# Row length of the four activation tables of a streamed decoder step: 288 elements instead of 264

## The chip, the cores and the metric

The kernel runs on one core of a Trainium2 chip. The metric is the device time of one execution in microseconds (us); of the kernel before there are three runs, 1912.89 to 1917.61, with a median of 1913.95 us.

## The reference

One inference step of a decoder trunk of two layers, for a prompt of 256 positions and 8 sample positions together. Each layer normalises its input, projects it once for four token mixers that work in parallel (retention, gated delta net, short convolution, pooling), gates and merges their projections, and adds one output projection. What matters here is the size of the projections; the mixers between them are left out.

```python
D_MODEL = 2048; SEQ = 256; DEPTH = 2; DEC_BATCH = 8
BRANCH_WIDTH = D_MODEL // 4
IN_COLS = 14 * BRANCH_WIDTH + 2 * GDN_HEADS + N_BRANCH * D_MODEL
...
def _layer(x, ...):
    h = _rms_norm(x, norm_g)
    z = h @ w_in                                   # (T, 2048) @ (2048, IN_COLS)
    (ret_q, ret_k, ret_v, ret_gate, gdn_qkv, gdn_gate, gdn_a, gdn_b,
     sc_b, sc_c, sc_h, sc_gate, pool_u, pool_gate, merge_logits) = jnp.split(z, idx, axis=-1)
    ...
    ys = jnp.stack([y_ret, y_gdn, y_sc, y_pool], axis=2)
    proj = jnp.einsum('btnc,ncd->btnd', ys, w_branch)
    gates = jax.nn.sigmoid(merge_logits.reshape(Bn, T, N_BRANCH, D_MODEL))
    merged = jnp.sum(gates * proj, axis=2)
    out = x + merged @ w_out
```

All weights are fp32 and are read once per layer.

## The kernel before

The 264 positions (256 of the prompt, 8 samples; `N = 264`) stand in the free dimension, channels on the 128 partitions. An activation of 2048 channels is a table of 16 tiles (`KT = 16`) of 128 x 264.

The weights come as one stream of 1216 units (`UNITS` = 608 for each layer). A unit holds four weight tiles of 128 x 128 (`UK = 4`) for the same 128 output channels and four tiles of the input in a row, so an output tile over 2048 channels takes four units. SyncE loads unit after unit into a ring of four slots, `raw`; ScalarE rounds each to fp32r into `whi` (L641); VectorE subtracts, and the rest goes into `wlo` (L1024). The activations are split the same way: `act_hi` and `act_lo` hold the two parts of the raw normed input, `y_hi` and `y_lo` first those of the input for the retention block, later those of the mixers' outputs and of the merged result.

TensorE's `product` is the only reader of a unit. It goes over the four tiles of the unit; for each it issues three matmuls of 128 x 264 into one PSUM bank, hi tile by high weights, lo tile by high weights, hi tile by low weights:

```python
                for k in range(UK):
                    w_h, w_l = whi[:, slot, k * P:(k + 1) * P], wlo[:, slot, k * P:(k + 1) * P]
                    mm(acc[bank][:, 0:N], w_h, hi[:, k0 + k, :], start=first and k == 0, stop=False)
                    mm(acc[bank][:, 0:N], w_h, lo[:, k0 + k, :], start=False, stop=False)
                    op = mm(acc[bank][:, 0:N], w_l, hi[:, k0 + k, :], start=False, stop=last and k == UK - 1)
                op.then_inc(unit_used, 1)
```

These are lines L1664, L1665 and L1666 of the profile. `op.then_inc(unit_used, 1)` gives the slot back; ScalarE's `split` waits for it, VectorE's `split` waits for ScalarE, and `unit` on TensorE waits for VectorE (`lo_ready`).

The order of the work is written by hand, engine by engine, and semaphores join the engines. In each layer the units run as GDN's input blocks (on act), retention's (on y), short convolution's and pooling's (on act), then the merge: for each of 16 output tiles and three branches four act units for the gate and one y unit for the branch (`units`), the same once more for GDN's branch, and last the output projection (on y). Between units of some blocks stand the mixers' own small matmuls ("side" in the profile). Wherever units follow each other without side work, the 16 tiles of a table are read in order, k = 0 to 15, and then from 0 again, or, in the merge, a group of four y tiles stands between two rounds of 16 act tiles.

In the built program the buffers ahead of the tables are 4,224 bytes of the system's, then `raw`, `whi` and `wlo` of 8,192 bytes a partition each, then `x` of 16,896. A table of 16 x 264 fp32 elements takes 16,896 bytes a partition.

Of the kernel before, what the change touches and what calls it, by code (L numbers as in the profile page):

```python
# [38 lines left out]
F32R = mybir.dt.float32r  # L39
# [6 lines left out]
KT = D_MODEL // P  # L46
BW = D_MODEL // 4
BT = BW // P
T = 256
NS = 8  # L50
N = T + NS
# [5 lines left out]

YT = {SCV: 0, POOL: BT, RET: 2 * BT, GDN: 3 * BT}
GW, SW, PH = 4, 3, 15


GE = GW - 1 + T + NS * GW
# [3 lines left out]
SC = SE - (SW - 1)  # L66


UK = 4
UC = UK * P  # L70
RING = 4
UB = KT // UK
TURN = 4 * UB
# [3 lines left out]

MSTAGE = 4 * MTURN
ROW0, KQ0, LEV0 = 4, 8, 14
QUAD = 32  # L80
SMALL = 5
LEVELS = 7
PLEVELS = LEVELS - 1
# [24 lines left out]
C_ID, C_ONE, C_TRI, C_NEG, C_PACK = 0, P, 2 * P, 3 * P, 4 * P  # L108
C_MASK = C_PACK + QUAD
C_UP = C_MASK + SMALL * QUAD  # L110
C_DM = C_UP + QUAD
C_COS = C_DM + BT * T
# [43 lines left out]
def trunk(nc, w_stream, w_pool, pool_in, x_in, params, consts, ret_in, gdn_in, y_out, y_tok, y_smp, hist_out,  # L156
          p_ret, p_gdn, s_ret, s_gdn):
    with ExitStack() as ctx:
        def sb(name, shape, dt=F32):
            return ctx.enter_context(nc.sbuf_tensor(name, [P] + shape, dt))  # L160
# [15 lines left out]
        wlo = sb("wlo", [RING, UC], F32R)  # L176

        x = sb("x", [KT, N])
        act_hi = sb("act_hi", [KT, N], F32R)
        act_lo = sb("act_lo", [KT, N], F32R)  # L180

        y_hi = sb("y_hi", [KT, N], F32R)
        y_lo = sb("y_lo", [KT, N], F32R)
        wide = sb("wide", [KT, N])
        rqkv = wide[:, 0:3 * BT, :].rearrange("p a n -> p (a n)")
        rq4 = rqkv.rearrange("p (h j n) -> p h j n", j=3, n=N)
# [25 lines left out]
        def late(shape):  # L212
            return shared("late", shape)
# [3 lines left out]
        tri, neg = con[:, C_TRI:C_TRI + P], con[:, C_NEG:C_NEG + P]  # L217
        packed = con[:, C_PACK:C_PACK + QUAD]

# [4 lines left out]

        wab = sb("wab", [(KT - 1) * 2 * BT + QUAD])
        ab = sb("ab", [3 * 2 * BT])
# [28 lines left out]
        attn = late([HC, P])  # L255
        TR = late([2 * HC, QUAD])
        Xs = late([HC, 2 * QUAD])
# [1399 lines left out]
        def _(pe):  # L1657
            mm = nc.tensor.matmul

            def product(bank, slot, hi, lo, k0, first, last):  # L1660
# [7 lines that stand above are left out]
# [18 lines left out]
            for l in range(DEPTH):  # L1686
                def blocks(unit, a, b, free, hi=act_hi, lo=act_lo, ready=None, per_unit=UK):

                    for j in range(a, b):
                        i = j // UB  # L1690
                        if j % UB == 0:
                            pe.wait_ge(bank_free[i % 4], free + BF)
                        if ready and j < UB:
                            pe.wait_ge(ready, l * UB * per_unit + per_unit * (j + 1))
                        unit(j, i % 4, hi, lo, UK * (j % UB), j % UB == 0, j % UB == UB - 1)

# [479 lines left out]
```

## Time and profile before

| | |
|---|---|
| median of three runs | 1913.95 us |
| the profiled execution | 1913.72 us, span 1911.6 us, granted clock 0.999 |
| PE busy | 1895.9 us (99%), 16757 matmuls |
| of them on L1664, L1665, L1666 | 3 x 4864 |
| VectorE, ScalarE, GpSimd busy | 68%, 55%, 8% |
| read from HBM | 341.59 MB, 185 GB/s over the span with what is written |

A matmul's row has a duration of about 283 ns, though the next one starts some 120 ns later: matmuls are pipelined, and their ends are modelled. So the busy time of PE says that PE always has one under way; how fast the stream runs is read from the starts. PEld is the load of the stationary operand, one for each matmul, and overlaps.

### The profile page before, as it was taken

What the parts mean: (1) busy time and instruction counts of PE and PEld (TensorE: products, weight loads), DVE (VectorE), ACT (ScalarE), POOL (GpSimd) and SP (SyncE); (2) the same over time, 40 slices, a digit from 0 to 9 for tenths busy, and PEclk for the clock granted to TensorE, in tenths of its full rate; (3) what the DMA queues carried; (4) which work ended last, traced back from release to release, by engine and by line L of the source; (5) the groups of instructions that cost most, each with busy time, mean ns of one, the idle gap of its engine ahead of it and who ended that gap; (6) DMA issues with size and microseconds to landing.
All of it is one profiled execution on the core that took longest, in us unless ns stands there. A gap on an engine that the chain in (4) does not pass through costs nothing.

```text
span 1911.6 us, 47898 instructions
## 1 busy us (share of the span) xinstructions
PE 1895.9 (99%) x16757; PEld 1870.7 (98%) x16757; DVE 1296.5 (68%) x2454; ACT 1054.1 (55%) x1970; POOL 143.7 (8%) x265
## 2 busy tenths in 40 slices
PE   9999999999999999999999999999999999999998
PEld 8999999999999999999999999999999999999998
DVE  7887666676665665666688776677665665656665
ACT  6556566545555554545555566565455555545554
POOL 1121111001000000000011111100100000000000
PEclk9999999999999999999999999999999999999999
DMA  7655666556665656665566556655566666666665
GB/s 243 187 160 178 208 196 198 186 161 183 196 202 185 189 175 182 175 187 182 180 182 185 163 175 213 230 171 177 173 195 185 208 190 177 179 182 181 174 183 182
DMA packets 186757, 356.39 MB, mean 186 GB/s; under 512 B 21296, under 2 KB 21776, under 8 KB 186608
## 3 DMA queue, kind: packets, MB, share of 16 engines
q1 hardware_dynamic: 178416, 326.04, 56.9%
q0 software_dynamic: 8192, 28.26, 4.7%
q8 instruction: 106, 1.74, 0.4%
q14 instruction: 43, 0.35, 0.1%
HBM read 341.59 MB, written 12.62 MB: 185 GB/s over the span
## 4 chain that ended last, share of the span: by engine, by line
PE 90%; DVE 4%; DMA 2%; ACT 2%; issue 1%; SPq 0%; DVEq 0%; ACTq 0%; POOLq 0%
PE acc L1664 29%; PE acc L1665 28%; PE acc L1666 28%; DMA raw<-w_stream 2%; DVE wlo L1024 1%; ACT whi L641 1%; PE side L1860 0%; DVE share L1105 0%; PE side L1725 0%; DVE share L1367 0%; DMA x<-x_in 0%; PE side L1936 0%; PE side L1904 0%; DMA share<-vrow_out 0%; DVE wide L1047 0%
## 5 line engine op out<-in xcount | busy, mean ns | idle before, releaser
L1024 DVE TENSOR_TENSOR wlo<-raw,whi 128x512 fp32r<-128x512 f32 x1219 | 832.3, 696 | 477.4 <-ACT whi L641 469.0
L641 ACT ACTIVATE whi<-raw 128x512 fp32r<-128x512 f32 x1219 | 753.9, 628 | 630.7 <-PE acc L1666 477.9
L1664 PE MATMUL acc<-act_hi,whi 128*128 128x264 f32 x3328 | 960.5, 289 | 5.1 <-DVE wlo L1024 4.2
L1666 PE MATMUL acc<-act_hi,wlo 128*128 128x264 f32 x3328 | 943.1, 283 | 0.0
L1665 PE MATMUL acc<-act_lo,whi 128*128 128x264 f32 x3328 | 942.6, 283 | 0.0
L1664 PEld LDWEIGHTS acc<-act_hi,whi 128*128 128x128 f32 x3328 | 626.7, 188 | 13.5 <-DVE wlo L1024 8.2
L1665 PEld LDWEIGHTS acc<-act_lo,whi 128*128 128x128 f32 x3328 | 627.5, 189 | 0.8
L1666 PEld LDWEIGHTS acc<-act_hi,wlo 128*128 128x128 f32 x3328 | 624.5, 188 | 0.0
L1664 PE MATMUL acc<-y_hi,whi 128*128 128x264 f32 x1536 | 439.4, 286 | 1.1 <-DVE wlo L1024 1.0
L1665 PE MATMUL acc<-y_lo,whi 128*128 128x264 f32 x1536 | 435.6, 284 | 0.0
L1666 PE MATMUL acc<-y_hi,wlo 128*128 128x264 f32 x1536 | 434.7, 283 | 0.0
L1664 PEld LDWEIGHTS acc<-y_hi,whi 128*128 128x128 f32 x1536 | 289.1, 188 | 3.4 <-issue 2.7
L1665 PEld LDWEIGHTS acc<-y_lo,whi 128*128 128x128 f32 x1536 | 289.2, 188 | 0.3
L1666 PEld LDWEIGHTS acc<-y_hi,wlo 128*128 128x128 f32 x1536 | 288.2, 188 | 0.0
L1408 DVE TENSOR_TENSOR share<-share,acc 128x264 f32<-128x264 f32 x96 | 41.1, 428 | 15.8 <-ACT share L869 8.3
L1410 DVE TENSOR_TENSOR wide<-wide,share 128x264 f32<-128x264 f32 (+1 forms) x96 | 41.6, 433 | 6.2 <-DVE share L1408 2.5
L651 ACT ACTIVATE share<-x 128x264 f32 x32 | 13.6, 425 | 49.7 <-DVEq L1632 49.7
L1105 DVE SCALAR_TENSOR_TENSOR share<-share,par 128x288 f32<-128x288 f32 x72 | 37.5, 520 | 2.0 <-DVE share L1099 1.1
L869 ACT ACTIVATE share<-acc 128x264 f32<-128x264 f32 x96 | 36.3, 378 | 0.2
L1216 DVE RECIPROCAL share<-share 128x264 f32<-128x264 f32 x16 | 28.8, 1798 | 0.0
L1031 DVE TENSOR_TENSOR osq<-osq,share 128x264 f32<-128x264 f32 x31 | 13.4, 434 | 22.5 <-ACT share L651 22.5
L588 POOL DMA_DIRECT2D drow_out<-drow x8 | 4.2, 528 | 300.7 <-ACT drow L879 300.7
(303 smaller groups left out, 1078.8 us busy)
## 6 DMA issues: line engine op xcount, KB each, us to landing
raw<-w_stream SPq DMA_DIRECT2D x1220, 256.0 KB, 2.8
state<-ret_in POOLq DMA_DIRECT2D x8, 512.0 KB, 5.8
share<-vrow_out POOLq DMA_DIRECT2D x8, 512.0 KB, 6.5
s_ret<-state POOLq DMA_DIRECT2D x8, 512.0 KB, 4.7
state<-gdn_in POOLq DMA_DIRECT2D x8, 512.0 KB, 5.2
share<-drow_out POOLq DMA_DIRECT2D x8, 512.0 KB, 5.4
s_gdn<-state POOLq DMA_DIRECT2D x8, 512.0 KB, 4.8
x<-x_in SPq DMA_DIRECT2D x4, 528.0 KB, 6.7
```

Of the source, the lines that this page charges most:

```text
L641: sc.activation(whi[:, s, :], raw[:, s, :], ACT.Copy).then_inc(hi_ready, 1)
L651: sc.activation(squares[:, buf, :], tile_of(x, k), ACT.Square).then_inc(sq_ready, 1)
L869: sc.activation(msig[:, p, :], acc[2 * p][:, 0:N], ACT.Sigmoid).then_inc(bank_free[2 * p], 1)
L1024: ve.tensor_tensor(wlo[:, s, :], raw[:, s, :], whi[:, s, :].bitcast(F32), ALU.subtract).then_inc(lo_ready, 1)
L1031: ve.tensor_tensor(sq_sum[:, :], sq_sum[:, :], squares[:, buf, :], ALU.add).then_inc(sq_added, 1)
L1105: ve.scalar_tensor_tensor(out=gconv[:, j, :], in0=gext[:, j, k:k + GC], scalar=col(par, Q_GCW + (it * 3 + j) * GW + k), in1=gconv[:, j, :] ...
L1216: ve.reciprocal(rn2[:, j, :], rn2[:, j, :]).then_inc(grn_step, 1)
L1408: ve.tensor_tensor(mprod[:, p, :], msig[:, p, :], acc[2 * p + 1][:, 0:N], ALU.mult).then_inc(bank_free[2 * p + 1], 1)
L1410: ve.tensor_tensor(dst, dst, mprod[:, p, :], ALU.add).then_inc(merged_ready, 1)
L1664: mm(acc[bank][:, 0:N], w_h, hi[:, k0 + k, :], start=first and k == 0, stop=False)
L1665: mm(acc[bank][:, 0:N], w_h, lo[:, k0 + k, :], start=False, stop=False)
L1666: op = mm(acc[bank][:, 0:N], w_l, hi[:, k0 + k, :], start=False, stop=last and k == UK - 1)
```

## The change

The four tables are allocated with rows of `ROW = T + QUAD` = 288 elements and used through a view of the first 264 of each row. `QUAD` is defined further up for this, with the same value. A row now takes 1,152 bytes; the other 24 elements are neither written nor read. Each table grows by 1,536 bytes a partition, and what is allocated after them stands up to 6,144 bytes further up. Every engine's instructions and their order stay as they were.

```diff
@@ -57,6 +57,7 @@
 GW, SW, PH = 4, 3, 15
+QUAD = 32
...
@@ -66,6 +67,7 @@
+ROW = T + QUAD
 UK = 4
...
@@ -77,7 +79,6 @@
 ROW0, KQ0, LEV0 = 4, 8, 14
-QUAD = 32
...
@@ -176,11 +177,11 @@
         x = sb("x", [KT, N])
-        act_hi = sb("act_hi", [KT, N], F32R)
-        act_lo = sb("act_lo", [KT, N], F32R)
-
-        y_hi = sb("y_hi", [KT, N], F32R)
-        y_lo = sb("y_lo", [KT, N], F32R)
+        act_hi = sb("act_hi", [KT, ROW], F32R)[:, :, 0:N]
+        act_lo = sb("act_lo", [KT, ROW], F32R)[:, :, 0:N]
+
+        y_hi = sb("y_hi", [KT, ROW], F32R)[:, :, 0:N]
+        y_lo = sb("y_lo", [KT, ROW], F32R)[:, :, 0:N]
```

## Rows read from the trace of the kernel before

**Rows 1.** The page: the chain that ended last, by line, shares of the span.

```profile
PE acc L1664 29%; PE acc L1665 28%; PE acc L1666 28%; DMA raw<-w_stream 2%; DVE wlo L1024 1%; ACT whi L641 1%; PE side L1860 0%; DVE share L1105 0%; PE side L1725 0%; DVE share L1367 0%; DMA x<-x_in 0%; PE side L1936 0%; PE side L1904 0%; DMA share<-vrow_out 0%; DVE wide L1047 0%
```

**Rows 2.** The page's costliest groups: count, busy us, mean ns, idle ahead, releaser.

```profile
L1664 PE MATMUL acc<-act_hi,whi 128*128 128x264 f32 x3328 | 960.5, 289 | 5.1 <-DVE wlo L1024 4.2
...
L1664 PE MATMUL acc<-y_hi,whi 128*128 128x264 f32 x1536 | 439.4, 286 | 1.1 <-DVE wlo L1024 1.0
```

**Rows 3.** Busy time by stretch: inside layer 2's output projection.

```profile
core 0: us, PE busy (x) PEld busy (x) DVE busy (x) ACT busy (x) POOL busy (x), PEclk, DMA share, GB/s
...
1808.00:1900.00 92.00, 92.00 (x762) 91.92 (x761) 57.44 (x100) 51.98 (x100) 0.00 (x0) 1.00 0.60 179
```

**Rows 4.** Groups by line at 1848.70 and 1851.10 us: busy us, ns of one.

```profile
L1665 PE MATMUL acc<-y_lo,whi 128*128 128x264 f32 x1 | 0.3, 278 | 0.0
...
L1664 PE MATMUL acc<-y_hi,whi 128*128 128x264 f32 x1 | 0.3, 290 | 0.0
```

**Rows 5.** Timeline, layer 2's output projection, tiles 0 to 8: start, duration.

```profile
1848.44 0.28 PE L1664 MATMUL acc<-y_hi,whi 128*128 128x264 f32 x1
...
1848.79 0.28 PE L1664 MATMUL acc<-y_hi,whi 128*128 128x264 f32 x1
...
1849.16 0.29 PE L1664 MATMUL acc<-y_hi,whi 128*128 128x264 f32 x1
...
1849.52 0.28 PE L1664 MATMUL acc<-y_hi,whi 128*128 128x264 f32 x1
...
1849.88 0.28 PE L1664 MATMUL acc<-y_hi,whi 128*128 128x264 f32 x1
...
1850.24 0.28 PE L1664 MATMUL acc<-y_hi,whi 128*128 128x264 f32 x1
...
1850.61 0.28 PE L1664 MATMUL acc<-y_hi,whi 128*128 128x264 f32 x1
...
1850.97 0.29 PE L1664 MATMUL acc<-y_hi,whi 128*128 128x264 f32 x1
...
1851.34 0.28 PE L1664 MATMUL acc<-y_hi,whi 128*128 128x264 f32 x1
```

**Rows 6.** Timeline, layer 1's output projection, tiles 0, 1, 4 and 5.

```profile
874.64 0.28 PE L1664 MATMUL acc<-y_hi,whi 128*128 128x264 f32 x1
...
875.00 0.28 PE L1664 MATMUL acc<-y_hi,whi 128*128 128x264 f32 x1
...
876.09 0.28 PE L1664 MATMUL acc<-y_hi,whi 128*128 128x264 f32 x1
...
876.45 0.28 PE L1664 MATMUL acc<-y_hi,whi 128*128 128x264 f32 x1
```

**Rows 7.** A wait (us, times, longest); busy time in the opening, as rows 3.

```profile
ACT whi L641 <- PE acc L1666: 477.9, 642, 2.7
...
0.00:107.00 107.00, 103.25 (x792) 99.55 (x793) 88.97 (x182) 64.62 (x123) 18.44 (x50) 1.00 0.69 208
```

**Rows 8.** By tile, copies of four tiles: ns min/median/max, first and last start.

```profile
L755 ACT ACTIVATE act_hi<-y_hi x8: 1067/1070/1072, 114.6 to 1132.3; - x8
```

**Rows 9.** Timeline, GDN's merge, after act tile 15: y tiles 12 to 15.

```profile
755.48 0.28 PE L1664 MATMUL acc<-y_hi,whi 128*128 128x264 f32 x1
...
755.85 0.28 PE L1664 MATMUL acc<-y_hi,whi 128*128 128x264 f32 x1
...
756.22 0.28 PE L1664 MATMUL acc<-y_hi,whi 128*128 128x264 f32 x1
...
756.58 0.28 PE L1664 MATMUL acc<-y_hi,whi 128*128 128x264 f32 x1
```

**Rows 10.** Timeline, retention block, after side matmuls: y tiles 1 to 3.

```profile
118.22 0.28 PE L1664 MATMUL acc<-y_hi,whi 128*128 128x264 f32 x1
...
118.58 0.29 PE L1664 MATMUL acc<-y_hi,whi 128*128 128x264 f32 x1
...
118.94 0.28 PE L1664 MATMUL acc<-y_hi,whi 128*128 128x264 f32 x1
```

## The prediction

> **What bounds the kernel now.** I read four views. The page's chain comes first [rows 1]: three lines of `product` on PE, L1664, L1665 and L1666, take 29%, 28% and 28% of the span on it, and what comes next, the stream's DMA, 2%. The costliest groups [rows 2] say how often such a line runs: 3328 times on the act tables and 1536 times on the y tables. So the stream is 4864 "tile passes" of three matmuls each: hi tile with the high weights, lo tile with the high weights, hi tile with the low weights. What a tile pass costs, from the start of its first matmul to the start of the next tile's first, sets the time of the kernel.
>
> Next, how tight that is. In layer 2's output projection [rows 3] PE starts 762 matmuls in 92.00 us, 120.7 ns each and 362 ns a tile pass, at a granted clock of 1.00 (2.4 GHz), while VectorE is busy 57 and ScalarE 52 of the 92 us. PE is busy all the while. At that clock 264 columns, one a cycle, would be 110 ns, so some 10 ns of every matmul are something else. The groups by line at two instants [rows 4] show that this something is in the matmul itself: its duration is 278 ns for one and 290 ns for another, with the same shapes, engine and clock.
>
> Last, what it goes with. The starts of L1664 over eight tiles in a row [rows 5] give the tile passes one by one; k is the tile's place in its table. They cost 0.35, 0.37, 0.36, 0.36, 0.36, 0.37, 0.36 and 0.37 us for k = 0 to 7, together 2.90 us, 362.5 ns on average. The 290 ns matmul of [rows 4] is the first of tile 7, the 278 ns one the second of tile 0. In the other layer [rows 6] tiles 0 and 4 cost 0.36 each. The rows are rounded to 10 ns, but tiles 1, 5 and 7 are dear and tiles 0 and 4 cheap: the four readings of these two (0.35 and 0.36, 0.36 and 0.36) average 357.5 ns.
>
> In the program a tile of 264 fp32 elements is 1056 bytes, 32 more than four times 256, and the buffers ahead of the tables add up to 128 bytes past a multiple of 256. So tile k starts at 128 + 32k modulo 256: tiles 0 and 8 at 128, tiles 4 and 12 at 0, tile 7 at 96. The places come round every eight tiles. The two places that all tiles will have afterwards are those of the two tiles that I called cheap.
>
> **What the change does, part by part.** No instruction is added, removed or moved on any engine; the operands' addresses change and nothing else. A tile now takes 1152 bytes, 4.5 times 256, so even tiles start at 128 and odd ones at 0. Each table grows by 1,536 bytes, six times 256, so whatever is allocated behind it keeps its place modulo 256.
>
> The gain: if each tile pass costs what tiles 0 and 4 cost now, 362.5 - 357.5 = 5.0 ns are saved 4864 times, 24.3 us, all of it on PE's path. The rounding leaves 355 to 360 for the cheap tiles, a saving of 7.5 to 2.5 ns and 36.5 to 12.2 us; I take the middle, the mean of the four readings.
>
> What is given back: a faster PE needs its weights earlier. ScalarE waits 477.9 us for L1666 to free a weight slot [rows 7], so the splitting has room nearly everywhere. The opening is the exception: VectorE is busy for 88.97 of the first 107 us and PE only for 103.25 [rows 7]. There I count no gain: 107 us times 5.0 / 362.5 is 1.5 us. Net 24.3 - 1.5 = 22.8 us.
>
> Costed at nothing: instructions that walk several tiles in one pattern now skip 24 elements at each row's end. The longest on ScalarE are the eight copies of four tiles, 1070 ns each [rows 8], 8.6 us in all; were they 10% longer, that would be 0.9 us on an engine with 477.9 us of waits for PE, which hide it. Without that cover it would be those 0.9 us. I exclude a gain, since the same elements are copied.
>
> The profiled execution took 1913.72 us, 2.1 us more than its span, and the median of the runs is 1913.95, so nothing has to be scaled: 1913.7 - 22.8 = 1890.9, say 1891 us.
>
> One rule speaks against all of this. [Rows 4 and 5] show a cost that changes between tiles which all start on a multiple of 32 bytes. The Trainium skill's page "Advanced Engine Details and Errata", section "SBUF Cachelines", gives SBUF lines of 16 bytes and full speed for accesses that stay on a line; by it all tiles would be alike, before and after, and the sum would be 0. The trace does not agree: 278 against 290 ns. The same skill's page "SBUF — State Buffer", section "A bandwidth-pool intuition that's wrong", gives TensorE a second, independent read port for weight loads, so that these could not disturb the stream either; no run here shows what disturbs it.
>
> **Rivals.** *The jump costs more than the place (slower).* Now each tile starts 32 bytes, modulo 256, behind the start of the one before. Afterwards it is 128 bytes each time. The trace has one case of another jump. In GDN's merge [rows 9] the first y tile, 12, lies at 0 as tile 4 does, and follows act tile 15 at 96: a jump of 160 modulo 256. Its pass (from 755.48 us) costs 0.37 us, where tile 4, reached by 32, costs 0.36. Against it: the effect is short, since from 756.22 on the passes are 0.36 again, and 128 is not 160. With 370 ns for every tile, 7.5 ns x 4864 = 36.5 us are added, 1950 us; with half of that 1932 us. This rival decides from 362.5 ns a tile pass upwards.
>
> *It evens out (no change).* Behind side matmuls the same tiles cost something else [rows 10]: tile 1, from 118.22 us, takes 0.36, where [rows 5] have 0.37. Then the cost would belong to a rhythm of loads and matmuls that finds itself anew in any layout, with an average near 362.5 ns. For it: the two units of four tiles in [rows 5] cost 1.44 and 1.46 us, nearly equal whatever their single tiles cost. Against it: tiles 0 and 4 are cheap in both layers. The time is then 1914, within 6 us. The Trainium skill's lines of 16 bytes would give the same, by another mechanism.
>
> *The change does not reach the engine:* if the tables stood elsewhere than the program says, the same 1914. The built program has the addresses as described, so this gets no chance of its own.
>
> **How the numbers follow.** The places 0 and 128 are seen to be cheap under one arrival, and dear under the one other that the rows show. So the forecast gets 0.46, the jump 0.34 and evening out 0.20. The predicted time is the forecast's, 1891 us, with a range of its own from 1877 to 1902. The range that is to hold 8 in 10 takes in the forecast's, evening out, and the nearer half of the jump: 1880 to 1940, with about 1 in 10 left out on each side, the best readings below and the jump at its full price above. A difference under 0.3% (some 6 us) cannot be told from none here; faster by more 0.46, within it 0.20, slower by more 0.34.
>
> **What would show it.** In the output projection of [rows 3], 92 us hold 762 matmuls now; a tile pass of 357.5 ns makes it 772, one of 370 ns 746. The starts of L1664 over eight tiles: 0.35 to 0.36 everywhere for the forecast, 0.37 everywhere or at every second tile for the jump, the old mixture in another order for evening out. The durations of the three lines: no 290 ns any more if the place decides. If the passes get shorter and the time does not, the idle time ahead of L1664 that `wlo` ends (4.2 and 1.0 us in [rows 2]) has grown instead. The prediction is wrong if odd and even tiles, both on the two good places now, cost clearly unlike amounts, or if both cost over 362.5 ns.

## The result, and the profile after

The changed kernel is slower: 1923.25 us (median of five runs, 1921.09 to 1923.99) against 1913.95 (five runs, 1912.89 to 1917.61). The ratio is 1.0038, with a 95% interval of 1.0027 to 1.0048; the two medians by themselves give 1.0049, so the change costs some 7 to 9 us. The prediction said 1891 us and faster. The time lies inside its range of 1880 to 1940, on the side of the rival that was called slower.

The page of the changed kernel, its chain by line and the costliest groups (lines are one further down than before; L1665 is `product`'s first matmul):

```profile
PE acc L1665 29%; PE acc L1666 28%; PE acc L1667 28%; DVE wlo L1025 2%; DMA raw<-w_stream 2%; ACT whi L642 1%; PE side L1861 0%; DVE share L1106 0%; PE side L1726 0%; DMA x<-x_in 0%; DVE state L1286 0%; PE side L1937 0%; PE side L1905 0%; DVE share L1368 0%; DVE wide L1048 0%
...
L1665 PE MATMUL acc<-act_hi,whi 128*128 128x264 f32 x3328 | 962.2, 289 | 4.6 <-DVE wlo L1025 4.0
...
L1665 PE MATMUL acc<-y_hi,whi 128*128 128x264 f32 x1536 | 441.1, 287 | 1.1 <-DVE wlo L1025 1.0
```

The same lines lead with the same shares as in [rows 1], and the idle time ahead of L1665 is no more than in [rows 2]. So PE waits no more than it did. What changed is the pace inside the stream. Busy time by stretch, inside the two output projections (columns as in [rows 3]):

```profile
868.50:960.50 92.00, 92.00 (x759) 92.00 (x758) 63.83 (x115) 50.48 (x98) 0.00 (x0) 1.00 0.63 177
1815.00:1907.00 92.00, 92.00 (x757) 91.95 (x757) 57.25 (x100) 51.42 (x100) 0.00 (x0) 1.00 0.55 177
```

In 92 us stand 759 and 757 matmuls where [rows 3] have 762, at the same clock of 1.00. Over the whole trace, the starts of stream matmuls that follow each other directly (less than 145 ns apart, some 14240 pairs) give a mean tile pass of 362.9 ns before and 365.0 after. 2.1 ns times 4864 is 10.2 us. The medians are 9.3 us apart, and the two executions that were traced 7.5 (spans of 1911.6 and 1919.1 us): PE sat idle for 1.8 us less, 13.9 us of the span instead of 15.7. So the longer passes account for all of the difference.

The timeline of L1665 shows how a pass costs what it does now. First layer 1's output projection, tiles 0 to 4, then layer 2's, tiles 0 to 4 (start, duration in us):

```profile
874.08 0.29 PE L1665 MATMUL acc<-y_hi,whi 128*128 128x264 f32 x1
...
874.45 0.29 PE L1665 MATMUL acc<-y_hi,whi 128*128 128x264 f32 x1
...
874.82 0.28 PE L1665 MATMUL acc<-y_hi,whi 128*128 128x264 f32 x1
...
875.18 0.28 PE L1665 MATMUL acc<-y_hi,whi 128*128 128x264 f32 x1
...
875.54 0.29 PE L1665 MATMUL acc<-y_hi,whi 128*128 128x264 f32 x1
...
1849.74 0.28 PE L1665 MATMUL acc<-y_hi,whi 128*128 128x264 f32 x1
...
1850.10 0.28 PE L1665 MATMUL acc<-y_hi,whi 128*128 128x264 f32 x1
...
1850.46 0.29 PE L1665 MATMUL acc<-y_hi,whi 128*128 128x264 f32 x1
...
1850.83 0.29 PE L1665 MATMUL acc<-y_hi,whi 128*128 128x264 f32 x1
...
1851.20 0.28 PE L1665 MATMUL acc<-y_hi,whi 128*128 128x264 f32 x1
```

Tiles 0 to 3 cost 0.37, 0.37, 0.36 and 0.36 in layer 1, and 0.36, 0.36, 0.37 and 0.37 in layer 2; to the nanosecond 372, 370, 359, 359 and the same turned by two. Tiles 0 and 2 stand at the same place (128), so do 1 and 3 (0), and in the two layers the same tile of the same table swaps its cost. The pattern repeats every four tiles, the places every two. Four tiles take 1460 ns; the two units of [rows 5] took 1.44 and 1.46. Even tiles cost 365.5 ns on average and odd ones 364.5, both over 362.5, which is one of the signs of being wrong that the prediction named.

### The profile page after: what moved, and what is told of

Same layout as the page of the kernel before. It is cut to its first block, busy times and chain, and to the rows that moved or that the text cites. A ratio compares the mean times of both kernels' runs of the same rounds, so it can differ in the third digit from the quotient of the medians.

```text
span 1919.1 us, 47926 instructions
## 1 busy us (share of the span) xinstructions
PE 1905.2 (99%) x16757; PEld 1880.7 (98%) x16757; DVE 1296.4 (68%) x2454; ACT 1054.8 (55%) x1970; POOL 146.2 (8%) x265
## 4 chain that ended last, share of the span: by engine, by line
PE 90%; DVE 4%; ACT 2%; DMA 2%; issue 1%; SPq 0%; DVEq 0%; ACTq 0%
PE acc L1665 29%; PE acc L1666 28%; PE acc L1667 28%; DVE wlo L1025 2%; DMA raw<-w_stream 2%; ACT whi L642 1%; PE side L1861 0%; DVE share L1106 0%; PE side L1726 0%; DMA x<-x_in 0%; DVE state L1286 0%; PE side L1937 0%; PE side L1905 0%; DVE share L1368 0%; DVE wide L1048 0%
## 5 line engine op out<-in xcount | busy, mean ns | idle before, releaser
L1665 PE MATMUL acc<-act_hi,whi 128*128 128x264 f32 x3328 | 962.2, 289 | 4.6 <-DVE wlo L1025 4.0
L1665 PEld LDWEIGHTS acc<-act_hi,whi 128*128 128x128 f32 x3328 | 625.6, 188 | 12.5 <-DVE wlo L1025 7.3
L1665 PE MATMUL acc<-y_hi,whi 128*128 128x264 f32 x1536 | 441.1, 287 | 1.1 <-DVE wlo L1025 1.0
L1665 PEld LDWEIGHTS acc<-y_hi,whi 128*128 128x128 f32 x1536 | 288.6, 188 | 3.2 <-issue 2.7
L1409 DVE TENSOR_TENSOR share<-share,acc 128x264 f32<-128x264 f32 x96 | 41.1, 429 | 15.7 <-ACT share L870 8.5
```

The costliest lines, as they stand in the source:

```text
L1409: ve.tensor_tensor(mprod[:, p, :], msig[:, p, :], acc[2 * p + 1][:, 0:N], ALU.mult).then_inc(bank_free[2 * p + 1], 1)
```

## The experiments

The theory of the prediction, "place": the place of a tile modulo 256 sets the cost of its pass. Its rivals are "jump" (the distance from tile to tile) and "rhythm" (stream and weight loads settle into a pattern of several matmuls, which places and jumps only steer). All costs below are of one tile pass in ns; "settled" is what recurs over many rounds in stretches without side matmuls, read from the starts. The times of the kernel before spread by some 9 us from run to run (1911.64 to 1921.04), so a single run's time says little by itself; the argument goes by the passes, which repeat to a nanosecond or two.

### Other steps from tile to tile

One number in the changed kernel (row280 and row296 alike):

```diff
-ROW = T + QUAD
+ROW = 272
```

For act320 and act312 the rows of 320 and 312 are for the act tables alone; y keeps 264.

```diff
-ROW = T + QUAD
+ROW = 320
...
-        y_hi = sb("y_hi", [KT, ROW], F32R)[:, :, 0:N]
-        y_lo = sb("y_lo", [KT, ROW], F32R)[:, :, 0:N]
+        y_hi = sb("y_hi", [KT, N], F32R)
+        y_lo = sb("y_lo", [KT, N], F32R)
```

Expected of rows of 272:

> Rows of 272 elements: tiles go on by 64 bytes modulo 256 (places 128, 192, 0, 64). If the place alone sets a tile pass's cost, these four cost what tiles 0, 2, 4 and 6 cost before (0.35, 0.36, 0.36, 0.36 us, 360 ns on average), 12 us less than before: 1902 us. If the cost grows with the jump from tile to tile, 64 lies between 32 (362.5 ns) and 128 (365 ns): 1914 to 1923. If it is a rhythm of several matmuls that the places only steer, tiles at the same place can cost different amounts, and the mean is anything from 357 to 370 ns a tile pass, 1887 to 1950 us.

Of 280:

> Rows of 280 elements: tiles go on by 96 bytes modulo 256, so all eight places occur as they did before, in another order. If the place alone counts, the sum over eight tiles is 2.90 us as before and the time 1914. If the jump counts, it is between those of rows of 272 and 288 elements, about 1920. If it is a rhythm, the eight costs are new ones and their sum differs from 2.90 us by up to 0.05, 1895 to 1935 us.

Of 320 in act:

> Rows of 320 elements in the two act tables alone: every act tile starts at 128 modulo 256, there is no jump at all from tile to tile. The y tables keep rows of 264. If the place alone counts, act tiles cost what tile 0 cost before, 355 ns, and 3328 passes save 7.5 ns each, 25 us: 1889. If the jump counts and a small one is good, the same direction. If it is a rhythm, the stretches on y keep their eight costs (2.90 us for eight) and those on act cost anything from 357 to 370 ns a pass, 1896 to 1939 us.

Of 296:

> Rows of 296 elements: tiles go on by 160 bytes modulo 256, the same as 96 the other way. If the mean cost depends on how far the jump is, it is about that of rows of 280 elements, 364 ns a pass, 1922 us. If it goes on rising with the step (360, 362.5, 363.4, 364.1, 365 for 0, 32, 64, 96, 128), about 366, 1930 us. A rhythm without such an order gives any mean from 357 to 370.

Of 312 in act:

> Rows of 312 elements in the two act tables: tiles go back by 32 bytes modulo 256, with all eight places as before, in the opposite order. If the distance of the jump counts, act passes cost 362.5 ns as before and the time is 1914. If only a start where the stream before would have gone on is good, they cost more, up to 366, and the time is up to 1926. If the place counts, the sum of eight is 2.90 us.

Measured:

| rows | step modulo 256 | settled pass, ns | time, us (before beside it) |
|---|---|---|---|
| 320 (act) | 0 | 360.0 most often, else 364.0 | 1910.89 (1915.98), ratio 0.9975 [0.9965, 0.9986] |
| 264 (before) | 32 | 362.5 | in brackets in each row |
| 272 | 64 | 363.4 | 1918.86 (1915.98), 1.0022 [1.0011, 1.0034] |
| 280 | 96 | 364.1 | 1923.25 (1915.98), 1.0039 [1.0023, 1.0055] |
| 288 (the change) | 128 | 365.0 | 1923.25 (1913.95), 1.0038 [1.0027, 1.0048] |
| 296 | 160 | 365.9 | 1925.59 (1915.45), one run |
| 312 (act) | 224, back by 32 | 365.0 | 1920.34 (1915.45), one run |

Place alone falls with these: rows of 280 have the same eight places as rows of 264 in another order, and their eight passes add up to 2913 ns instead of 2900; with 312 it is 2920. The tile at 96, 371 before, costs 362 with rows of 280, and the one at 128, 357 before, costs 370. The distance of the jump does not explain it either: back by 32 costs 365.0, on by 32 costs 362.5. The mean does rise with the step from 0 to 160, at this one position of the tables; the runs below show that another position has another mean with the same step.

In act320 all act tiles stand at one place without a jump, and yet they don't all cost the same. Busy time by stretch in the blocks of act units that open layer 1 and layer 2:

```profile
60.00:100.00 40.00, 40.00 (x335) 40.00 (x335) 34.31 (x73) 22.19 (x43) 8.41 (x16) 1.00 0.61 184
985.00:1045.00 60.00, 60.00 (x496) 60.00 (x496) 50.00 (x106) 31.73 (x61) 8.48 (x22) 1.00 0.60 183
```

By the starts, passes in the first block cost 356 and 364 in turn (360 on average), and in the second 360, 370, 357, 366 and 367 over and over (364). A unit has four passes and a table 16, so a cycle of five belongs to neither; this is the plainest sign of a rhythm of several matmuls.

### Moving the tables, and the weights with them

```diff
+        pad = sb("pad", [16])
         act_hi = sb("act_hi", [KT, N], F32R)
```

(tables64; in all64 the same line stands ahead of `raw`.)

> The kernel before with 64 bytes left free ahead of the tables: every tile moves by 64 bytes, the ring of weights stays. If a tile's place sets its cost, the pattern of eight moves by two tiles: the matmul of 290 ns, the first of tile 7 before, is the first of tile 5 now (place 96). If it is a rhythm without regard to the place, it stays at tile 7 or moves freely. In both cases the sum of eight is 2.90 us and the time 1914.

> The kernel before with 64 bytes left free ahead of the ring of weights, so that weights and tables move together. With the tables alone moved, the dear matmul went from tile 7 to tile 5. If the place modulo 256 itself makes a tile dear, it is at tile 5 here as well. If it is the tile's place relative to the weights that are loaded meanwhile, it is back at tile 7, as before the move. The sum of eight tiles is 2.90 us and the time about 1915 either way.

The groups by line at one instant of layer 2's output projection, 1846.55 us in tables64 and 1846.46 us in all64 (busy us, ns):

```profile
L1665 PE MATMUL acc<-y_hi,whi 128*128 128x264 f32 x1 | 0.3, 290 | 0.0
```

The row is the same in both, but by its start it is tile 5's first matmul in tables64 (started 1846.51) and tile 7's in all64 (1846.42). In tables64 the whole pattern has moved by two tiles (366, 357, 358, 368, 361, 371, 357, 363 for k = 0 to 7), in all64 it is the old one. The times are 1915.59 (before 1915.98) and 1914.92 (before 1916.66). So with one and the same step the place does steer the cost, and it is the place relative to the ring of weights, not the address as such. (`raw`, `whi` and `wlo` moved together, so these two runs don't tell TensorE's loads from the other engines' work on the ring.)

### Less of a weight load, more of a stream

```diff
-                    w_h, w_l = whi[:, slot, k * P:(k + 1) * P], ...
-                    mm(acc[bank][:, 0:N], w_h, hi[:, k0 + k, :], ...)
+                    mm(acc[bank][0:96, 0:N], w_h[:, 0:96], hi[:, k0 + k, :], ...)
```

(ld96, the other two matmuls alike; the banks are set to zero once.)

> The kernel before with every stream matmul on 96 of 128 weight columns, which leaves a quarter of the output channels out of each product. The moving columns stay 264. If the 10 ns over 110 that a matmul takes come from the reads of the next weights beside the stream, fewer of them leave less: 115 to 118 ns a matmul, 1830 to 1870 us. If the load of the weights as a whole is what a matmul waits for, a quarter less of it lets the matmul fall to 111 or 113 ns, 1770 to 1800 us. If weights have no part in it, 120.9 ns and 1914 us remain.

```diff
+                    n = N + 8 * (k < UK - 1)
-                    mm(acc[bank][:, 0:N], w_h, hi[:, k0 + k, :], ...)
+                    mm(acc[bank][:, 0:n], w_h, h_t, ...)
```

(wide272; `h_t` is the tile and the first 8 columns behind it.)

> The kernel before with 272 moving columns for three of each four tiles, the 8 more being the start of the next tile, whose products go to columns that nobody reads. If the streaming of the columns sets the pace, 8 columns at 2.4 GHz are 3.3 ns more for 10944 matmuls, 36 us: 1950 us. If the load of the next weights does, nothing is added: 1914, give or take 10 for another rhythm.

The weight load of the first matmul and, from busy time by stretch, the first output projection, first in the kernel before, then in ld96:

```profile
L1664 PEld LDWEIGHTS acc<-act_hi,whi 128*128 128x128 f32 x3328 | 626.7, 188 | 13.5 <-DVE wlo L1024 8.2
...
866.00:958.00 92.00, 92.00 (x763) 92.00 (x763) 63.95 (x116) 50.63 (x98) 0.00 (x0) 1.00 0.58 179
...
L1666 PEld LDWEIGHTS acc<-act_hi,whi 128*96 128x96 f32 x3328 | 538.1, 162 | 13.7 <-DVE wlo L1024 9.2
...
866.00:958.00 92.00, 92.00 (x765) 92.00 (x764) 63.19 (x113) 49.67 (x95) 0.00 (x0) 1.00 0.60 182
```

wide272, the same view:

```profile
868.50:960.50 92.00, 92.00 (x739) 92.00 (x738) 59.65 (x108) 47.70 (x92) 0.00 (x0) 1.00 0.60 176
```

A weight load of 96 columns takes 162 instead of 188 ns, and the stream hardly notices: 765 matmuls in 92 us instead of 763, 1915.17 us against 1916.66. The dear and cheap tiles are other ones, though (361, 364, 362, 362, 361, 365, 361, 357; eight take 2893 ns). Eight more moving columns in three of four tiles cost 1965.02 - 1916.66 = 48 us, more than the 36 that 2.4 GHz would take; no other layout or order of the matmuls cost more than 17 (pair528 below). So the stream of moving columns is what PE's time mainly consists of. With a quarter less of the loads beside it other passes are dear, but the passes on the whole are not cheaper by more than 1 ns. (ld96 also writes 96 instead of 128 PSUM partitions, so the move of the pattern may come from that.)

### A layout without a jump from tile to tile

hi and lo tile of one k side by side in a row of 576 elements, nine times 256 bytes:

```diff
-        act_hi = sb("act_hi", [KT, N], F32R)
-        act_lo = sb("act_lo", [KT, N], F32R)
+        act = sb("act", [KT, 576], F32R)
+        act_hi, act_lo = act[:, :, 0:N], act[:, :, N:2 * N]
```

(pair576, and the same for y. Ahead of `act` pair576_64 has 64 bytes free, pair576_224 has 224. In pair576_lo128 the lo tile starts at element 288.)

> The hi and lo tile of one k stand in one row of 576 elements, the lo tile right behind the hi tile. From tile to tile there is no jump; inside a pass the lo tile lies 32 bytes on modulo 256, and the next hi read goes back by 32. If the jump between tiles counts, a pass costs 360 ns as in the act tables with rows of 320, 1902 us. If every jump counts alike, two of 32 a pass cost twice what one did (2.5 ns): 365 ns, 1926 us. A rhythm: 350 to 370 for all tiles alike, 1853 to 1950 us.

> The layout without a jump from tile to tile, with both tables 64 bytes further up and the weights left where they are: every hi tile at 192, every lo tile at 224, instead of 128 and 160. If a place is cheap or dear by itself, these tiles cost something else than 360 ns: 192 is where tile 2 cost 366 before. If only the arrival counts, it is 360 ns again, 1905 us. If the rhythm of stream and weight loads settles by their relative place, it is one figure for all tiles, between 350 and 370 ns.

> The same with 224 bytes: every hi tile at 96, where the dearest tile of the kernel before stood (371 ns a pass, one matmul of 290 ns), every lo tile at 128. If the place is dear by itself, a pass costs about 371 ns, 1955 us. If only the arrival counts, 360 ns and 1905 us. If the rhythm settles by the relative place, one figure for all tiles between 350 and 370.

> The layout without a jump from tile to tile, with the lo tile 128 bytes on from the hi tile modulo 256 instead of 32: hi at 128, lo at 0, the two places of the change. If these two are cheap by themselves, 357 ns a pass or less, 1890 us. If jumps inside a pass cost as those between tiles did (2.5 ns more for 128 than for 32, and there are two), 365 ns, 1928 us. A rhythm: one figure for all tiles, between 350 and 370.

Busy time by stretch inside layer 1's output projection, in the order pair576, then pair576_64, pair576_224 and pair576_lo128:

```profile
873.00:953.00 80.00, 80.00 (x669) 80.00 (x668) 54.86 (x98) 44.05 (x84) 0.00 (x0) 1.00 0.59 181
```

```profile
873.00:953.00 80.00, 80.00 (x663) 80.00 (x663) 54.44 (x97) 44.00 (x84) 0.00 (x0) 1.00 0.59 181
```

```profile
873.00:953.00 80.00, 80.00 (x657) 80.00 (x657) 55.29 (x101) 44.26 (x85) 0.00 (x0) 1.00 0.59 177
```

```profile
873.00:953.00 80.00, 80.00 (x659) 80.00 (x659) 54.60 (x98) 42.76 (x81) 0.00 (x0) 1.00 0.59 177
```

669, 663, 657 and 659 matmuls in 80 us. The starts give 360 for every tile in pair576; 361 and 366 in turn in pair576_64 (363.4 on average, though all tiles stand at one place); 367 for every tile in pair576_224; several patterns around 365 in pair576_lo128. In time: 1907.86 against 1915.45 (ratio 0.9955 [0.9939, 0.9971]) for pair576, and in single runs 1916.11, 1928.90 and 1924.60 against 1914.18. pair576 beats both kernels. It has a jump of 32 either way in each pass, and costs what act320 mostly costs without any. The same layout further up (pair576_64 and pair576_224) costs 3 to 7 ns more: arrival is not all of it, the place relative to the weights counts too.

### The two doubts that were left

Does the forecast's other place, 0, cost little by itself, and is it the jump of 128 that makes the change dear? act320 with all tables 128 bytes further up (`pad = sb("pad", [32])`), and the changed kernel with all tables 64 bytes further up (`pad = sb("pad", [16])`).

> Rows of 320 elements in the act tables, as in act320, with all tables 128 bytes further up: every act tile, hi and lo, at 0 modulo 256, the other of the change's two places, and no jump. If 0 is a cheap place by itself, as the prediction had it, act passes cost 360 ns or less, 1911 us or less. If its 0.36 us before came from the arrival, it is one figure for all act tiles between 361 and 370 ns, 1915 to 1945 us.

> The changed kernel with all tables 64 bytes further up: tiles at 192 and 64 in turn, the jump from tile to tile is 128 as before the move. If the jump of 128 sets the mean, a pass costs 365 ns again, 1923 us. If the places do, it moves by 1 ns or more, 5 us or more, to either side.

act320_128, busy time by stretch in the blocks of act units that open layer 1 and layer 2:

```profile
60.00:100.00 40.00, 40.00 (x336) 40.00 (x335) 34.37 (x73) 21.83 (x43) 8.45 (x16) 1.00 0.63 184
985.00:1045.00 60.00, 60.00 (x488) 60.00 (x488) 49.71 (x104) 31.87 (x63) 9.01 (x22) 1.00 0.62 181
```

That is 8.4 matmuls a us in the one block and 8.1 in the other, on the same table at the same place without any jump. The starts say 360 for every tile in the first, and 369 and 371 in turn (370) in the second, for some 50 and 75 us without a change between. In the rest of the run stretches of the one and the other take turns, and the figure changes only where side matmuls, the other table or a pause of PE stand between: layer 2's block opens with 360 and costs 370 from 970.73 us on, where PE started a matmul and the next one 183 ns later. On y, where rows and jumps are those of the kernel before, the old pattern has moved by four tiles, as 128 bytes are four steps of 32. The time was 1917.86 against 1914.18. after64 has the change's jump of 128 and costs 365 and 362 in turn, 363.3 on average, 1915.41 against 1914.18. The jump alone does not make 365.

### Jumps inside the pass

```diff
         act_hi = sb("act_hi", [KT, N], F32R)
+        pad = sb("pad", [32])
         act_lo = sb("act_lo", [KT, N], F32R)
```

(lo128, and the same ahead of `y_lo`.)

> The kernel before with the lo tables moved by 128 bytes against the hi tables: of three arrivals in a tile pass, one stays at 32 bytes and two become 128. If the mean cost rises with the size of the jumps, as rows of 264, 272, 280 and 288 gave 362.5, 363.4, 364 and 365 ns a pass, two more jumps of 128 cost at least 2.5 ns a pass each: 367 or more, 1938 us or more. If the jumps do not matter and rows of 288 merely hit a bad rhythm, it is anything from 357 to 370, with no reason for the upper end.

In pair528 rows have 528 elements with lo behind hi, and the matmul with the low weights comes second:

```diff
+                    mm(acc[bank][:, 0:N], w_l, hi[:, k0 + k, :], ...)
                     mm(acc[bank][:, 0:N], w_h, lo[:, k0 + k, :], ...)
-                    op = mm(acc[bank][:, 0:N], w_l, hi[:, k0 + k, :], ...)
```

> Rows of 528 elements with the lo tile right behind the hi tile, and the order of the three matmuls changed to hi by high weights, hi by low weights, lo by high weights. Two of three streams now start where the one before ended, modulo 256; the tiles go on by 64. If a start that goes straight on is cheap, a pass costs less than the 360 ns of no jump at all: 352 to 358, 1865 to 1890 us. If every jump counts, 364 ns and more, 1920 us. A rhythm: anything from 350 to 370.

lo128 came to 1921.11 against 1916.66, passes from 350 to 371 and 364.2 on average: two more jumps of 128 add 1.7 ns to the 362.5 of before, not the 5 that costs by the jump would add. pair528 came to 1932.23 against 1915.45 (1.0089 [1.0071, 1.0107]), 366.7 a pass. Streams that begin where the last one ended are not cheap for that reason.

## Why the prediction was wrong

**What bounds the kernel** was right. The stream on PE sets the time, a pass costs 362.5 ns over eight tiles, and wide272 shows that moving columns are what it mainly consists of. Every kernel's span followed its mean pass, taken 4864 times, to within some 7 us.

**Reading the cheap tiles** was right as a reading: the trace's starts give 357 and 358 ns for tiles 0 and 4, and the rounded rows had given 357.5. But the rounding hid the rest of the pattern: tile 3, at neither of the two places, costs 357 too, and tile 2 with 366 is dearer than tile 1 with 363.

**The step that failed** is "if each tile pass costs what tiles 0 and 4 cost now". It took a cost seen in one sequence for a property of the place. Seen in other sequences, the place 128 costs 360 (pair576), 356 to 370 in act320, 370 (rows of 280), and 359 or 372 by turns (the change itself); the place 0 costs 360 or 370 with nothing changed but how the stretch was entered (act320_128). Under the change two passes of four cost 359 and two about 371, 365.0 on average, where the sum had 357.5 for each. The cost is that of a pattern over several matmuls, which the place relative to the weights, the arrival and the entry steer together. The rows had this in them: [rows 9] showed the place 0 dear after another arrival, and [rows 10] tile 1 at another cost after side matmuls (360 ns by the trace's starts, against 363). The prediction gave them to rivals, and let the forecast rest on the one arrival that the change was to abolish.

**The rival of the jump** had the sign and not the size: 2.5 ns a settled pass (365.0 against 362.5) and 9.3 us between the medians, not 7.5 ns and 36.5 us. Its mechanism is not borne out as it stood, since after64 has the same jump and costs 363.3.

**The rival of evening out** was right that a rhythm finds itself anew in any layout. It was wrong that its average stays near 362.5: settled averages ran from 360 to 367 for layouts that differ in nothing but addresses, 1.9% of a pass, and to 370 in stretches of act320_128.

**What was costed at nothing** held. Copies of four tiles, by tile, in the changed kernel:

```profile
L756 ACT ACTIVATE act_hi<-y_hi x8: 1067/1070/1073, 115.0 to 1136.3; - x8
```

The same 1070 ns as in [rows 8]. The 1.5 us to be given back in the opening could not be seen, as there was no gain to give back.

**What stays open:** why a given layout settles at 360 and another at 367. The runs show what the figure depends on; they don't show the mechanism, and no figure here was foretold from another layout's. That matmul streams and weight loads meet somewhere on their way out of SBUF is suggested by tables64 against all64 and by ld96, but not shown.

## What to carry to other kernels

A cost that goes with an address in one trace is the cost of that address in that sequence. Before a layout is changed for it, look in the same trace for the same address reached otherwise; if it costs something else there, the layout must be measured, not added up. Where a stream is read in one fixed rhythm, a layout in which every tile stands at the same place modulo 256 leaves few patterns to try, and a run or two of shifts chooses among them: pair576 averaged 360, 363 or 367 by its position. It need not leave one figure: act320 and act320_128, with all act tiles at one place, each ran at two averages.

## What the runs showed of the hardware

- A matmul of 264 fp32r columns, each with its own weight load, took 120.0 ns on average at the granted clock of 1.00 in the fastest layout (pair576, settled; single ones 116 to 124), not the 110 that one column a cycle at 2.4 GHz comes to, and single ones took 115 to 133 elsewhere, in patterns that repeat to a nanosecond or two round after round.
- The pattern of dear matmuls followed the place of the moving tiles relative to the ring of weights (tables64, all64), and was another when the weight load had 96 columns instead of 128 (162 instead of 188 ns), with hardly any change of the mean: 2893 against 2900 ns for eight tiles.
- One and the same loop over the same addresses ran at 360 or at 370 ns a tile for 50 to 75 us at a time, by how it was entered (act320_128; 360 or 364 in act320).
